# A mixer block on one core: the split of the RWKV output moves from GpSimd to ScalarE and VectorE, and filler matmuls are dealt out anew

**Profile.** One profiled execution on the slowest core, in us unless ns is written; L12 is line 12 of the kernel. 1 busy time (PEld: TensorE's weight loads), 2 busy tenths in 40 slices (PEclk: granted clock), 3 DMA queues, 4 the chain that ended last, 5 costly groups with the idle time before them and its releaser, 6 DMA issues.

```text
span 2422.7 us, 33721 instructions
## 1 busy us (share of the span) xinstructions
PE 2360.8 (97%) x12944; PEld 1920.7 (79%) x12944; DVE 1372.9 (57%) x1559; ACT 654.4 (27%) x1060; POOL 807.0 (33%) x428
## 2 busy tenths in 40 slices
PE   7999999999999999899999999999999999999997
PEld 6788888888887888787787788888878787777775
DVE  7755375446536544666547745544541387657766
ACT  4311221131113112243242211111122445114541
POOL 2311231131113115313465433333334445422164
PEclk9999999999999999999999999999999999999998
DMA  3211211121112116545434111111124333211123
GB/s 144 75 53 53 71 61 44 53 70 62 53 53 68 55 53 194 177 144 191 164 123 147 58 46 44 51 43 52 43 70 138 122 122 101 64 62 36 35 79 113
DMA packets 61904, 205.22 MB, mean 85 GB/s; under 512 B 6240, under 2 KB 10464, under 8 KB 61152
## 3 DMA queue, kind: packets, MB, share of 16 engines
q1 hardware_dynamic: 40560, 138.76, 18.2%
q10 hardware_dynamic: 21232, 64.80, 7.2%
HBM read 167.36 MB, written 36.18 MB: 84 GB/s over the span
## 4 chain that ended last, share of the span: by engine, by line
PE 87%; DVE 7%; ACT 2%; DVEq 1%; issue 1%; POOL 1%; DMA 0%; POOLq 0%; ACTq 0%
PE psg L491 9%; PE psg L490 9%; PE psg L486 9%; PE psg L618 7%; PE psg L623 6%; PE psg L625 6%; PE psa L718 1%; PE psg L1220 1%; PE psg L1213 1%; PE psg L1218 1%; PE psb L705 1%; PE psg L1263 1%; PE psg L1261 1%; PE psg L1257 1%; PE psb L714 1%; PE psa L553 1%
## 5 line engine op out<-in xcount | busy, mean ns | idle before, releaser
L401 POOL CAST whi<-wraw 128x1024 fp32r<-128x1024 f32 (+1 forms) x176 | 192.1, 1092 | 1379.0 <-PE psg L618 516.8
L403 POOL TENSOR_TENSOR wlo<-wraw,whi 128x1024 fp32r<-128x1024 f32 (+1 forms) x176 | 461.0, 2619 | 25.4 <-issue 0.2
L491 PE MATMUL psg<-xhi,wlo 128*128 128x512 f32 x1008 | 401.6, 398 | 0.0
L486 PE MATMUL psg<-xhi,whi 128*128 128x512 f32 x1008 | 397.3, 394 | 3.6 <-issue 1.9
L490 PE MATMUL psg<-xlo,whi 128*128 128x512 f32 x1008 | 397.3, 394 | 0.0
L618 PE MATMUL psg<-xhi,whi 128*128 128x512 f32 x640 | 261.0, 408 | 0.0
L625 PE MATMUL psg<-xhi,wlo 128*128 128x512 f32 x640 | 259.7, 406 | 0.0
L623 PE MATMUL psg<-xlo,whi 128*128 128x512 f32 x640 | 257.1, 402 | 0.0
L486 PEld LDWEIGHTS psg<-xhi,whi 128*128 128x128 f32 x1008 | 189.2, 188 | 50.6 <-issue 5.1
L490 PEld LDWEIGHTS psg<-xlo,whi 128*128 128x128 f32 x1008 | 189.2, 188 | 49.4 <-issue 0.7
L491 PEld LDWEIGHTS psg<-xhi,wlo 128*128 128x128 f32 x1008 | 189.2, 188 | 43.8
(11 more groups left out here) (613 smaller groups left out, 4827.4 us busy)
## 6 DMA issues: line engine op xcount, KB each, us to landing
wraw<-w SPq DMA_DIRECT2D x224, 512.0 KB, 3.5
later_scratch<-stage ACTq DMA_DIRECT2D x40, 512.0 KB, 2.6
xres<-xt ACTq DMA_DIRECT2D x4, 1024.0 KB, 10.7
RV<-later_scratch SPq DMA_DIRECT2D x4, 1024.0 KB, 11.1
RG<-later_scratch SPq DMA_DIRECT2D x4, 1024.0 KB, 5.6
later_scratch<-rstage ACTq DMA_DIRECT2D x8, 512.0 KB, 2.6
mgr<-later_scratch ACTq DMA_DIRECT2D x8, 512.0 KB, 3.6
mgt<-later_scratch ACTq DMA_DIRECT2D x8, 512.0 KB, 4.5
```

The costliest lines, as they stand in the source:

```text
L401: pool.tensor_copy(whi[:, u, 0:width], wraw[:, u, 0:width])
L403: pool.tensor_tensor(wlo[:, u, 0:width], wraw[:, u, 0:width], whi[:, u, 0:width].bitcast(F32), ALU.subtract).then_inc(w_ready, 1)
L486: mm = pe.matmul(ps[:, cols], whi[:, slot, w_cols], rhs_hi(k, cols), start=(k == 0), stop=False)
L491: mm = pe.matmul(ps[:, cols], wlo[:, slot, w_cols], rhs_hi(k, cols), start=False, stop=(k == kts - 1))
```

**Timings so far.**

| | us |
|---|---|
| median of 3 runs | 2422.53 |
| lowest and highest run | 2421.31, 2424.5 |
| profiled execution, its own time | 2424.5 |
| its span in the profile | 2422.7 |
| TensorE matmul busy | 2360.8 (97%) |
| VectorE busy | 1372.9 (57%) |
| ScalarE busy | 654.4 (27%) |
| GpSimd busy | 807.0 (33%) |

**Computes.**

```python
def first_block(x, positions, ...):
    hn = rms_norm(h, norm_mix_pre[l])
    p = hn @ w_in[l]
    p_rw, p_ret, g_rw, g_ret = _split(p, IN_SIZES)
    y_rw = rwkv7_mixer(p_rw, ...)          # per head: a recurrence over 1024 steps, group norm, bonus, gate
    y_ret = retention_mixer(p_ret, positions)
    merged = sigmoid(g_rw) * (y_rw @ w_branch_rw[l]) + sigmoid(g_ret) * (y_ret @ w_branch_ret[l])
    h = h + rms_norm(merged @ w_out[l], norm_mix_post[l])
    f = conv_ffn(rms_norm(h, norm_ffn_pre[l]), ...)
    return h + rms_norm(f, norm_ffn_post[l])

# inside rwkv7_mixer, for every token:
    S = S * w_t + (S @ -kk_t) (kk_t * a_t)^T + v_t k_t^T
    y = S @ r_t
# then: y = group_norm_heads(y) * lnx_w + lnx_b, plus the bonus (r*k*r_k summed) * v, times the gate g
```

**Change tried.** GpSimd no longer makes the high and low parts of the four RWKV outputs: ScalarE casts the high parts behind `keys(0)`, and VectorE makes the low parts in the first retention pair, behind the states. GpSimd can go on to the weight blocks of the branch product at once. The store of `YB` moves from the beginning of the next pair to the end of its own, and the initial store of zeros falls away; the eviction of the last later tile (`normed_half(LATER - 1)`) and its store move behind the end of `YB`. Within a group, `ATL` is made ahead of the levels and not behind them, and the two halves of the odd later tile are evicted one level later. The fillers of a pair are dealt out anew: 13 fewer ahead of `rw_prep`, four more in each group (1, 2 and 1), and three fewer behind the groups, where TensorE now waits for the last output ahead of the fillers.

```diff
-SPLIT_BEFORE = {"yret": 0, "merged": 8, "cat": 16}
+SPLIT_BEFORE = {"yrw": 0, "yret": 4, "merged": 12, "cat": 20}
@@ SyncE
-                sp.dma_start(yrw[r][:, :], yrw_d[:, r + 1, :]).then_inc(sem("yrw_in"), 16)
+                sp.dma_start(yrw[r][:, :], yrw_d[:, r, :]).then_inc(sem("yrw_in"), 16)
...
-            sp.wait_ge(sem("yrw_done"), PAIRS + 1)
+            sp.wait_ge(sem("yrw_done"), PAIRS)
@@ GpSimd
-            pool.wait_ge(g_full, T_BRW)
-            pool.wait_ge(sem("yrw_in"), 16 * (PAIRS - 1))
-            for j in range(PAIRS):
-                if j == PAIRS - 1:
-                    pool.wait_ge(sem("yrw_done"), PAIRS + 1)
-                pool.tensor_copy(xhi[:, j, :], yrw[j][:, :])
-            pool.drain()
-            for j in range(PAIRS):
-                pool.tensor_tensor(xlo[:, j, :], yrw[j][:, :], xhi[:, j, :].bitcast(F32), ALU.subtract
-                                   ).then_inc(sem("y_pool"), 1)
             split_blocks(B_BRW, B_MRG, PAIRS * P)
@@ TensorE, the loop over the pairs
-                fill(46)
+                fill(33)
                 pe.wait_ge(sem("rw_prep"), i + 1)
...
-                    fill(5)
+                    fill(6)
 
                     pe.wait_ge(sem("sc_out"), 16 * i + 4 * g + 4)
...
-                    fill(4)
+                    fill(6)
 
                     pe.wait_ge(sem("at_unit"), 4 * i + g + 1)
...
                     mm.then_inc(sem("x_full"), 1)
-                    fill(5)
+                    fill(6)
...
                     pe.wait_ge(sem("g0_ready"), 4 * i + g + 1)
-                    pe.wait_ge(sem("at_low"), 4 * i + g + 1)
...
-                fill(16)
                 pe.wait_ge(sem("y_out"), 8 * i + 8)
+                fill(13)
                 pe.wait_ge(sem("hd_sq"), 2 * i + 2)
@@ TensorE, the branch product
-                        pe.wait_ge(sem("y_pool"), PAIRS)
+                        pe.wait_ge(sem("op_split"), SPLIT_BEFORE["yrw"] + PAIRS)
...
-                            if j and half == 0 and k == 0:
+                            if half == 0 and k == 0:
                                 mm.then_inc(w_used, 1)
...
-                    if p == 0 and h == 0 and c == 0:
-                        mm.then_inc(w_used, 1)
@@ VectorE, the loop over the pairs
+                    v.wait_ge(sem("at_hi"), 4 * i + g + 1)
+                    tt(ATL[:, :, :], SC[:, :, 0:P], ATH[:, :, :].bitcast(F32), SUB)
                     for lv in range(1, LEVELS):
...
-                        if lv in (2, 3):
-                            normed_half(2 * g + 1, lv - 2)
+                        if lv in (3, 4):
+                            normed_half(2 * g + 1, lv - 3)
...
-                    v.wait_ge(sem("at_hi"), 4 * i + g + 1)
-                    tt(ATL[:, :, :], SC[:, :, 0:P], ATH[:, :, :].bitcast(F32), SUB).then_inc(sem("at_low"), 1)
...
                 head_factor(2 * i + 2)
-                for half in range(2):
-                    normed_half(LATER - 1, half)
                 tt(YB[:, :], YB[:, :], flat(psa), MUL).then_inc(sem("gn_nrm"), 1)
                 v.wait_ge(sem("gn_aff"), i + 1)
                 tt(YB[:, :], YB[:, :], BON[:, :], ADD)
                 v.drain()
                 tt(YB[:, :], YB[:, :], G[:, :], MUL).then_inc(sem("yrw_done"), 1)
+                for half in range(2):
+                    normed_half(LATER - 1, half)
@@ VectorE, retention
                 mm.then_inc(sem("r_states"), 1)
+                if p == 0:
+                    for j in range(PAIRS):
+                        operand_low("yrw", j, yrw[j][:, :], j)
                 v.wait_ge(sem("rg_sig"), p + 1)
@@ ScalarE, the loop over the pairs
-                s.wait_ge(sem("yrw_done"), i + 1)
-                s.dma_start(yrw_d[:, bass.ds(i, 1), :].rearrange("p a t -> p (a t)"), YB[:, :]
-                            ).then_inc(sem("yrw_stored"), 16)
...
-                store_later(LATER - 1)
                 s.wait_ge(sem("gn_nrm"), i + 1)
                 act(YB[:, :], YB[:, :], IDN, scale=pp[:, 8:9], bias=pp[:, 9:10]).then_inc(sem("gn_aff"), 1)
+                s.wait_ge(sem("yrw_done"), i + 1)
+                s.dma_start(yrw_d[:, bass.ds(i, 1), :].rearrange("p a t -> p (a t)"), YB[:, :]
+                            ).then_inc(sem("yrw_stored"), 16)
+                store_later(LATER - 1)
@@ ScalarE, retention
             keys(0)
+            s.wait_ge(sem("yrw_in"), 16 * (PAIRS - 1))
+            for j in range(PAIRS):
+                operand_high(yrw[j][:, :], j)
             gate_sigmoid(0)
```

More of the change, by code:

```diff
@@ L1372, in _ @@
             v.memset(SC[:, :, :], 0.0)
-            v.memset(YB[:, :], 0.0).then_inc(sem("yrw_done"), 1)
             v.wait_ge(sem("pos_in"), 32)
@@ L1656, in _ @@
                 if p == 0:
-                    v.wait_ge(sem("y_pool"), PAIRS)
+                    v.wait_ge(sem("yrw_stored"), 16 * PAIRS + 16)
                 if p + 1 < PAIRS:
@@ L2241, in _ @@
                 s.sem_inc(sem(f"stored{b}"), 16)
+            s.sem_inc(sem("yrw_stored"), 16)
             s.wait_ge(sem("rot_stored"), 64)
@@ L2707, in _ @@
                 if j in BY_POOL:
-                    s.wait_ge(sem("y_pool"), PAIRS + BY_POOL.index(j) + 1)
+                    s.wait_ge(sem("y_pool"), BY_POOL.index(j) + 1)
                 else:
```

**Estimate beforehand.** The prediction took the RWKV loop to be bound by TensorE, which hardly stands still. Its terms summed as 2422.5 + 10.8 + 1.7 - 3 - 0.4 = 2431.6 us; it predicted 2432 us, range 2424 to 2437.

**After the run.** New time over old: 1.0072, so slower.

| | before | after |
|---|---|---|
| median, us | 2422.23 | 2440.36 |
| lowest to highest, us | 2421.31 to 2424.5 | 2438.03 to 2442.3 |
| span of the profiled execution, us | 2422.7 | 2443.2 |
| TensorE matmul busy, us | 2360.8 | 2367.4 |
| mean granted TensorE clock | 0.993 | 0.991 |

The changed kernel takes 1.0072 times as long (95% interval 1.0059 to 1.0084), 18 us more, where 2432 us had been forecast. The profiled execution took 2444.97 us, 4.6 us above the median and the slowest of the 21 executions of the changed kernel on record (their median is 2439.74 us), so its sums come out a little larger than the medians.

The account below looks back on a forecast made before the run.

Parts of the forecast that it names:

- The wait for the bonus product: Before each pair's groups: 13 fillers fewer, VectorE's chain no shorter, TensorE waits about 2.7 us; four pairs, +10.8 us.
- the way to a faster kernel that the forecast had allowed for: VectorE's operations ahead of the bonus product run undisturbed, 2.7 us waits vanish, hand-over gives 5 us: about 2418 us; faster 0.12.
- ATL ahead of the levels: In the last group: making ATL earlier saves about 0.4 us.
- The end of a pair: Behind the groups: the wait for the last output, now ahead of the fillers, costs about 0.4 us, four times: +1.7 us.
- The hand-over to retention: From the RWKV loop to retention: 5 us of new waiting in front, 8 us less behind, -3 us once.

**Why the prediction was wrong in size, though right in direction.**

The main cause is the new dealing of the fillers. 13 filler matmuls (work that does not depend on the chain) were taken from ahead of TensorE's wait for VectorE's bonus product, where the fillers had covered the whole wait with 0.47 us to spare. With the new dealing alone on the kernel before, the time was 2438.07 us, 16.3 us more; with the fillers put back in the changed kernel (and the odd tile's eviction with them) it was 2423.70 us, which cannot be told from before.

- **The wait for the bonus product: right.** It had been forecast that VectorE's chain would not get shorter, that TensorE would wait 2.7 us in each pair, and that fillers in the groups would only cost their time: +10.8 us. The waits are 2.56 us each, 10.2 us in sum. (The forecast's own rows give this better than its sum did: the spare time was 792.44 less 791.97, 0.47 us and not 0.4, and 13 fillers of 0.233 us less 0.47 us are 2.56 us.) VectorE's bonus product ended 12.07 us behind the start of its sums in both kernels, so the way to a faster kernel that the forecast had allowed for, an undisturbed and shorter chain on VectorE, did not open. A group's steps are longer by just the four fillers they were given (in the groups behind the first, 3.30 us from the scores to the transposes as before, and the next three steps 2.49, 2.29 and 1.84 us for 2.26, 1.83 and 1.61).

- **The clock behind the wait: the step that was left out.** The forecast priced a standstill at its own length. Behind the 2.56 us waits the granted clock fell in three of four pairs, to 0.50 over 6.2 us in the third (the lower of the two levels, 1.2 GHz), and the stretch of 3.3 us behind the wait took up to 6.2 us: 6.1 us more in the four pairs of the profile. With 11 matmuls of no use in the place of the wait the clock stayed at 1.00 in all four pairs and the kernel took 2436.49 us, 3.9 us less than the changed kernel (3.3 us less than the median of all its 21 executions), though the bonus product came no earlier. The trace of the kernel before showed such a price already: behind its 6.0 us standstill at the hand-over twelve matmuls took 5.3 us (978.43 to 983.72) at a granted clock of 0.50, where twelve at full speed take 2.8 us. The Trainium skill, "TensorE: Matmul & The Clock Gate", section "What's actually happening", says that the lower clock is the default state and that activity releases the engine from it; the fall behind three of the four standstills and its absence where TensorE was kept busy agree with that.

- **ATL ahead of the levels: the wrong sign.** ATL is the low part of a group's score block, and the levels are the chain of small dependent products that follows in the group. Making ATL first had been counted as 0.4 us won in the last group. 0.3 us were won there (6.37 to 6.06 us), but in the first group of each pair ATL now meets GpSimd's low part of a weight block, takes 2.5 us in place of 0.68 and holds back the first level: the levels take 18.98 us for 17.90, 4.3 us in four pairs. In the first group it takes both edits: ATL's new place, and the fillers, with which GpSimd's split of the next weight block moves into the group. With the old fillers and ATL in its new place, the split ended about 2 us before ATL began there, and ATL took 0.68 us; the meeting then lay in the second group, where ATL took 1.64 us and the levels 0.4 us longer. The Trainium skill, "SBUF — State Buffer", section "SBUF: two separate sides", says that a VectorE operation with two SBUF inputs, as ATL is, and a GpSimd operation that reads SBUF (the on-chip memory) hold a shared pair of ports one at a time for a whole instruction; the trace agrees, ATL ending 0.54 us after GpSimd's instruction. In the kernel before, such meetings stretched ATL to 2.32 us in the last group of the last pair and to 1.42 us in the second group of every pair, and there it stood behind the levels, which took 17.9 us in all groups. The forecast reckoned with the last group only.

- **The end of a pair: right.** +1.7 us was forecast for the wait for the last output, which now stands ahead of the fillers. It is 0.38 us of standstill and, with the steps around it, 0.45 us a pair, 1.8 us in sum.

- **The hand-over to retention: right in its two parts, but the clock was left out here too.** About 5 us of new waiting in front and 8 us less behind were forecast, -3 us. The new wait is 4.56 us; behind it, the old one fell from 6.0 to 0.76 us, and the branch product starts at full clock, which is worth another 2.5 us. But the small matmuls behind the new wait ran at a granted clock of 0.78 (985 to 997 us): the 16 of the second value product took 3.78 us, and 1.99 us before. So the gain is 1.1 us in this profile.

By the profile, then, the forecast missed 6.1 us of clock and 4.4 us at ATL (4.0 lost where 0.4 won had been forecast); the rest came within 2 us of it. The range ended at 2437 us and the median is 2440.36 us.

What stays open: why the clock fell behind three of the four equal standstills and not behind the fourth, and how much of the 18.1 us between the medians ATL makes. Its 4.3 us are read from the traces; with ATL put back behind the levels the kernel took 2438.50 us, 1.9 us less, which is within the noise.

**What to carry to other kernels.**

Filler work is a budget: before some of it is moved, subtract the end of the releasing operation from the start of the waiting one. Here that was 0.47 us, so 3.0 us of fillers taken away became 2.6 us of standstill, and the places they went to had none to fill. Price a standstill of TensorE at its length plus what the clock takes behind it, which here was up to another 2.9 us, and look for both where a moved operation lands and what the other engines do there at that moment.

**What the runs showed that was not expected.**

A standstill of 2.56 us was enough for the lower clock in 9 of 12 cases (four pairs each in three kernels: the changed one, the one before with the new dealing of the fillers alone, and the changed one with ATL put back behind the levels), at a cost of 1.4 to 2.9 us each; in the other three the work behind took 3.29 or 3.30 us, as if nothing had been. Shorter standstills were not safe either: in the kernel before, a wait of 1.54 us for VectorE's states in the first retention pair had a clock of 1.00 behind it, but behind two waits of 1.7 and 1.9 us with 1.7 us of work between them the clock fell to 0.50; in the changed kernel the same two waits left it at 1.00.

Wherever ATL began while a GpSimd operation with two inputs was running, 27 times in the six traces of this case, it ended 0.54 to 0.55 us behind that operation, and took from 0.99 to 2.53 us accordingly.
